# A chunked state-space scan: skip input added in the output's bank by TensorE, rows of summed decays from a rounded table

## The edit

The sums of the decays of all heads are made once, as a table of 32 rows x 512, by four matmuls. The table is cut into three rounded parts (high, middle, low), which lie on 96 partitions, and a selection matrix made of three identity blocks has a column for each row; in the scan one matmul with a broadcast column of it writes what four matmuls wrote before, and adds the parts. The skip input (scaled by L1939) is multiplied with the identity into the output's bank, and the output's products accumulate onto it, each now 64 columns wide where six of eight were 128 wide. GpSimd's add is gone, and its product with silu(z) reads what VectorE or ScalarE moved out of the bank.

```diff
+        self.ARr, self.SMr = (put("r_" + n, n, F32R) for n in (..., "AR", "SM"))
+        self.sel = M.SMr[:, at + 32:at + 64]
+        self.rest, self.mid = M.scr[0][0:32, :], M.ARr[0:32, 20992:21504]
+        self.rows = M.ARr[:, 22528:23040]
...
 def decay_dve(q, M, O, n):
+    e.tensor_tensor(O.selt, M.IDN[:, 0:32], M.IDN[:, 32:64], ALU.add)...
+    e.tensor_tensor(O.sel, O.selt, M.IDN[:, 64:96], ALU.add)...
+    yield
+    q.wait_ge("c_pl", n, 23)
+    q.wait_ge("dr_a", n, "hi")
+    e.tensor_tensor(O.rest, M.ps("dr_p", n)[0:32, :], O.rows[0:32, :].bitcast(F32),
+                    ALU.subtract).then_inc(*q.up("dr_d", n, "rest"))
+    yield
+    q.wait_ge("dr_a", n, "mid")
+    e.tensor_tensor(O.rows[64:96, :], O.rest, O.mid.bitcast(F32), ALU.subtract).then_inc(*q.up("dr_d", n, "lo"))
...
 def decay_act(q, M, O, n):
+    yield
+    q.wait_ge("dr_p", n)
+    q.e.copy(O.rows[0:32, :], M.ps("dr_p", n)[0:32, :]).then_inc(*q.up("dr_a", n, "hi"))
+    yield
+    q.wait_ge("dr_d", n, "rest")
+    q.e.copy(O.mid, O.rest).then_inc(*q.up("dr_a", n, "mid"))
+    q.wait_ge("dr_a", n, "mid")
+    q.e.copy(O.rows[32:64, :], O.mid.bitcast(F32)).then_inc(*q.up("dr_a", n, "at"))
...
 def decay_pe(q, M, O, n, ring):
+    for y in range(4):
+        mm = q.e.matmul(M.banks[b][0:32, y * P:(y + 1) * P], O.AA.rearrange("p (j y) -> p j y", y=4)[:, :, y], M.TRI,
+                        start=True, stop=True)
+    mm.then_inc(*q.up("dr_p", n))
...
 def ssd_pe(q, M, O, n):
+    q.wait_ge("dr_a", n, "at")
+    q.wait_ge("dr_d", n, "lo")
...
-                for y in range(4):
-                    k = h8 + hh * 4 + y
-                    mm = e.matmul(M.banks[b][:, y * P:(y + 1) * P], O.AA[:, k:k + 1].broadcast_to((P, P)), M.TRI,
-                                  start=True, stop=True)
-                mm.then_inc(*q.up("s_br", x, hh))
+                j = h8 // 4 + hh
+                e.matmul(M.banks[b][:, :], O.sel[0:96, j:j + 1].broadcast_to((96, P)), O.rows[0:96, :], start=True,
+                         stop=True).then_inc(*q.up("s_br", x, hh))
...
+            q.wait_ge("s_g", x1, "xk")
+            e.matmul(M.banks[b0][:, :], M.IDN, O.XS[:, c, g * 512:(g + 1) * 512], start=True, stop=False)
...
-                    ys = slice(hx * 64, hx * 64 + (128 if y < 3 else 64))
+                    ys = slice(hx * 64, hx * 64 + 64)
                     mm = e.matmul(M.banks[b0][:, ys], M.scr[(2 * x1 + i) % 4][:, y * P:(y + 1) * P], O.xd[x1 % 3][:, ys],
-                                  start=True, stop=True)
+                                  start=False, stop=(hx == 3))
...
 def ssd_pool(q, M, O, n):
-        xs, y = O.XS[:, c, g * 512:(g + 1) * 512], O.y[x % 3]
-        q.wait_ge("s_d" if c else "s_a", x, "y")
-        q.wait_ge("s_g", x, "xk")
-        e.tensor_tensor(y, y, xs, ALU.add).then_inc(*q.up("s_g", x, "y"))
+        y = O.y[x % 3]
         zz = O.Z[:, c, g * 512:(g + 1) * 512]
         q.wait_ge("z_a", n, 3, 3)
-        q.wait_ge("s_g", x, "y")
+        q.wait_ge("s_d" if c else "s_a", x, "y")
         e.tensor_tensor(zz, zz, y, ALU.mult).then_inc(*q.up("s_g", x, "z"))
```

More of the change, by code:

```diff
@@ L131, in __init__ @@
             put("f_" + n, n, F32) for n in ("H", "X", "W", "AR", "CP", "RP", "KC", "WR", "SM", "SP"))
-        self.Xr, self.WS, self.ARr = (put("r_" + n, n, F32R) for n in ("X", "WS", "AR"))
+        self.Xr, self.WS, self.ARr, self.SMr = (put("r_" + n, n, F32R) for n in ("X", "WS", "AR", "SM"))
         self.banks = [ctx.enter_context(nc.psum_tensor(f"ps{i}", [P, 512], F32)) for i in range(8)]
@@ L1695, in __init__ @@
         self.dtT = M.scr[4][0:32, :]
+        at = M.small
+        self.selt, _ = M.sm(32), M.sm(32)
+        self.sel = M.SMr[:, at + 32:at + 64]
+        self.rest, self.mid = M.scr[0][0:32, :], M.ARr[0:32, 20992:21504]
+        self.rows = M.ARr[:, 22528:23040]
 def by8(x):
@@ L1723, in decay_dve @@
     e.tensor_tensor(O.ED, M.ps("dc_p", n)[:, 128:256], O.AC, ALU.subtract).then_inc(*q.up("dc_d", n, "ed"))
+    e.tensor_tensor(O.selt, M.IDN[:, 0:32], M.IDN[:, 32:64], ALU.add).then_inc(*q.up("dr_d", n, "sel0"))
+    q.wait_ge("dr_d", n, "sel0")
+    e.tensor_tensor(O.sel, O.selt, M.IDN[:, 64:96], ALU.add).then_inc(*q.up("dr_d", n, "sel"))
+    yield
[6 more added lines that the diff above has]
+    e.tensor_tensor(O.rows[64:96, :], O.rest, O.mid.bitcast(F32), ALU.subtract).then_inc(*q.up("dr_d", n, "lo"))
 def decay_act(q, M, O, n):
@@ L1773, in decay_pe @@
     q.e.matmul(M.banks[b][:, 128:256], M.ONE, O.AA, start=True, stop=True).then_inc(*q.up("dc_p", n))
+    b, old = M.take(("dr_p", n), ring.next(), ("dr_d", n, "rest"))
+    if old:
+        q.wait_ge(*old)
+    for y in range(4):
+        mm = q.e.matmul(M.banks[b][0:32, y * P:(y + 1) * P], O.AA.rearrange("p (j y) -> p j y", y=4)[:, :, y], M.TRI,
+                        start=True, stop=True)
+    mm.then_inc(*q.up("dr_p", n))
     yield
```

## What the kernel has to compute

```python
def ssd_chunked_scan(x, a, b_in, c_in):
    '''Mamba-2 SSD. x: (B, S, H, P) already multiplied by dt, a: (B, S, H) = dt * A,
    b_in, c_in: (B, S, G, N) shared by the H/G heads of a group.
    h_t = exp(a_t) h_{t-1} + x_t b_t^T,  y_t = h_t c_t.'''
    acum = jnp.cumsum(a.reshape(bsz, nc, C_CHUNK, groups, rep), axis=2)
    seg = jnp.exp(jnp.where(tri, acum[:, :, :, None] - acum[:, :, None, :], -jnp.inf))
    cb = jnp.einsum('bnlgd,bnsgd->bnlsg', cc, bc)
    y_diag = jnp.einsum('bnlsgr,bnsgrp->bnlgrp', cb[..., None] * seg, xc)
    ...
    return (y_diag + jnp.moveaxis(y_off, 0, 1)).reshape(bsz, seq, heads, p)
# around it: y = scan + d_skip * xs;  y = rmsnorm of groups(y * silu(z));  out = y @ w_out
```

## The kernel as it stood

| | |
|---|---|
| measured time, median of 3 (lowest to highest) | 3768.68 us (3764.7 to 3769.16) |
| the profiled execution's own time, its span | 3769.82 us, 3767.8 us |
| TensorE matmul, weight load | 3615.6 us (96%), 3044.8 us (81%) |
| VectorE | 1652.9 us (44%) |
| ScalarE | 1403.9 us (37%) |
| GpSimd | 303.6 us (8%) |
| mean granted clock of TensorE | 0.986 |

### One profiled run, no edit

How to read it: one execution, slowest core, us unless ns; L and a number is a source line. 1 busy time by engine, 2 the same in 40 slices (tenths; PEclk the granted TensorE clock), 3 DMA queues, 4 the chain that set the end, 5 groups by cost and what they waited for, 6 DMA issues and landing times.

```text
span 3767.8 us, 44977 instructions
## 1 busy us (share of the span) xinstructions
PE 3615.6 (96%) x18716; PEld 3044.8 (81%) x18716; DVE 1652.9 (44%) x2741; ACT 1403.9 (37%) x2457; POOL 303.6 (8%) x278
## 2 busy tenths in 40 slices
PE   7999998999999999999899999888999998899999
PEld 6888877888888888878788888777888877688887
DVE  3332456543324332654843324675433347653332
ACT  3322464342324222544642224355422244543221
POOL 0000003300000000003700000130000002200000
PEclk9999999999999999999999999999999999899999
DMA  4332311023233332321023322210223322003332
GB/s 136 96 95 95 92 54 48 12 93 98 95 98 99 95 97 88 96 86 56 29 84 110 97 95 86 58 45 1 90 95 95 101 69 63 23 23 101 95 97 88
DMA packets 235978, 299.30 MB, mean 79 GB/s; under 512 B 10240, under 2 KB 180352, under 8 KB 235776
## 3 DMA queue, kind: packets, MB, share of 16 engines
q1 hardware_dynamic: 235632, 295.71, 25.1%
q10 hardware_dynamic: 144, 0.72, 0.1%
HBM read 294.29 MB, written 2.10 MB: 79 GB/s over the span
## 4 chain that ended last, share of the span: by engine, by line
PE 69%; issue 16%; DVE 8%; ACT 5%; POOL 2%; DMA 0%; SPq 0%; DVEq 0%; ACTq 0%; POOLq 0%
PE ps L334 11%; PE ps L335 11%; PE ps L336 11%; PE ps L373 6%; PE ps L375 5%; PE ps L374 5%; PE ps L603 3%; PE ps L604 3%; PE ps L605 3%; PE ps L1195 2%; PE ps L885 1%; PE ps L920 1%; PE ps L667 1%; PE ps L669 1%; PE ps L668 1%
## 5 line engine op out<-in xcount | busy, mean ns | idle before, releaser
L279 DVE TENSOR_TENSOR r_WS<-f_W,r_WS 128x1024 fp32r<-128x1024 f32 (+2 forms) x561 | 656.3, 1209 | 485.4 <-ACT r_WS L270 485.3
L334 PE MATMUL ps<-r_X,r_WS 128*128 128x512 f32 x2208 | 863.3, 391 | 5.3 <-DVE f_AR L821 2.3
L336 PE MATMUL ps<-r_X,r_WS 128*128 128x512 f32 x2208 | 859.6, 389 | 0.0
L335 PE MATMUL ps<-r_X,r_WS 128*128 128x512 f32 x2208 | 859.2, 389 | 0.0
L270 ACT CAST r_WS<-f_W 128x1024 fp32r<-128x1024 f32 (+2 forms) x561 | 548.9, 1026 | 384.1 <-DMA f_W<-in_ffn_w_down 203.7
L334 PEld LDWEIGHTS ps<-r_X,r_WS 128*128 128x128 f32 x2208 | 414.6, 188 | 91.5 <-DVE f_AR L821 3.1
L336 PEld LDWEIGHTS ps<-r_X,r_WS 128*128 128x128 f32 x2208 | 414.5, 188 | 86.5
L335 PEld LDWEIGHTS ps<-r_X,r_WS 128*128 128x128 f32 x2208 | 414.7, 188 | 84.4
L748 DVE TENSOR_TENSOR f_AR<-ps,f_AR 128x512 f32<-128x512 f32 x132 | 91.3, 691 | 801.7 <-PE ps L336 760.5
L735 ACT CAST r_AR<-f_AR 128x512 fp32r<-128x512 f32 x132 | 81.9, 621 | 801.6 <-DVE f_AR L748 801.6
L373 PE MATMUL ps<-r_WS,r_AR 128*128 128x512 f32 x688 | 268.7, 390 | 1.3 <-DVE r_AR L1483 1.3
(11 more groups left out here) (367 smaller groups left out, 5071.7 us busy)
## 6 DMA issues: line engine op xcount, KB each, us to landing
f_W<-in_ffn_w_gate SPq DMA_DIRECT2D x88, 512.0 KB, 3.5
f_W<-in_ffn_w_up SPq DMA_DIRECT2D x88, 512.0 KB, 3.5
f_W<-in_ffn_w_down SPq DMA_DIRECT2D x88, 512.0 KB, 3.7
f_W<-in_w_gate_up SPq DMA_DIRECT2D x88, 512.0 KB, 3.5
f_W<-in_w_down SPq DMA_DIRECT2D x44, 512.0 KB, 3.8
f_W<-in_odd_w_in SPq DMA_DIRECT2D x40, 512.0 KB, 3.6
f_W<-in_even_w_in SPq DMA_DIRECT2D x24, 512.0 KB, 3.6
f_W<-in_w_in SPq DMA_DIRECT2D x20, 512.0 KB, 3.6
```

What stands on the lines that cost most here:

```text
L279: q.e.tensor_tensor(l, M.raw_of(t), h.bitcast(F32), ALU.subtract).then_inc(*q.up("w_lo", t))
L334: q.e.matmul(bank, wh[:, k - k0, js], x[0][:, k, :], start=(k == 0), stop=False)
L335: q.e.matmul(bank, wh[:, k - k0, js], x[1][:, k, :], start=False, stop=False)
L336: mm = q.e.matmul(bank, wl[:, k - k0, js], x[0][:, k, :], start=False, stop=(k == nk - 1))
```

## On the chip

About level: a run takes 0.26% less time than it did.

The changed kernel takes 3759.11 us (median of 11 runs) against 3768.16 us of the kernel before (11 runs): ratio 0.9974, 95% interval 0.9966 to 0.9982, so 9.8 us less by the ratio, faster by an interval that stays below 1. The profiled execution of the changed kernel took 3759.11 us, its span is 3757.3 us, 10.5 us shorter than before's.

What follows compares the result with a forecast made beforehand. The prediction took GpSimd to limit the scan until VectorE is full at the end, with VectorE's idle time bounding the gain. Sum: 10 + 1.3 - 1, about 10.5 us less, 3758 us, range 3750 to 3765.

Steps and rivals of the forecast that it cites:

- The add on GpSimd: Scan before VectorE is full: nine adds, 14 us, leave GpSimd; VectorE can give at most 13.9 us idle; 10 us gained.
- The end of the scan: Last stretch of the scan, VectorE full at 20.38 of 21 us: GpSimd isn't the limit, its gain is worth nothing.
- The first rows: First step's row products: 1.80 us on the chain become two products of 0.23 us, 1.3 us sooner.
- the table, predicted 1 us against: Ahead of the scan: four products on TensorE cost about 1 us; cutting on VectorE and ScalarE hides beside the projections.
- What TensorE has to do: Scan: row products fall from 32.9 to 7.4 us, identity product adds 17.5; TensorE does 8 us less, stays behind.
- The rival, that the clock falls: Early in the scan TensorE's clock falls to half, its products take twice as long and bind: 3785 us; slower 0.07.

## Afterwards

### Why the prediction was right, and what it left out

The main cause is GpSimd's add of the skip input, which stood on the path: with the add left out and nothing else changed the kernel took 0.9971 of the time before (0.9959 to 0.9982), 10.9 us less, and the whole change gave 9.8 us (0.9974, 0.9966 to 0.9982). The prediction was about 10.5 us less (10 + 1.3 - 1, exactly 10.3), 3758 us; measured 3759.11 us. In what follows the scan's 16 steps are counted from 0, and a step is marked by the start of GpSimd's last operation in it, the output's product with silu(z).

**The add on GpSimd, predicted 10 us.** The reasoning was that nine adds of 1.56 us, 14 us, go from the stretch in which GpSimd was full, and that VectorE, which keeps all of its work, can give no more than its idle time there, 13.9 us. The 10 itself was chosen below this bound, and no row gave it: that it came so close is in part luck. Measured: with the add left out, step 0's product comes 10.83 us after the scan's start in place of 12.20, 1.4 us sooner, and the eight steps behind it take 44.2 instead of 52.2 us, both with the change and with the add left out. Together 9.3 us. The argument from idle time holds: in these eight steps VectorE is busy 38.87 us before and 38.77 us in the changed kernel, and its idle time falls from 13.3 to 5.5 us.

But VectorE stopped the rest in a part of the steps only (us between the products of two steps):

| steps | before | the change | add left out | chain of waits of the changed kernel |
|---|---|---|---|---|
| 0 to 3 | 20.86 | 15.92 | 15.93 | TensorE, then VectorE from 1775.8 us |
| 3 to 5 | 11.89 | 11.83 | 11.84 | VectorE |
| 5 to 8 | 19.46 | 16.47 | 16.48 | GpSimd to 1807.6 us, then ScalarE |

From step 3 to step 5, where VectorE is the chain with 5.91 us a step, nothing was gained: GpSimd has one scaling less to do there and took 5.95 us a step with the add. The gain came from the three steps ahead, 4.9 us, and the three behind, 3.0 us. In those three GpSimd is the chain again. Its three adds of 1.7 us are gone, but the four operations that are left took 4.66 us a step on the chain before, and 5.59 and 5.52 us in the two steps that lie on the changed kernel's chain (scalings of up to 1.46 us where they took 1.0). So in these steps GpSimd itself set the pace and not VectorE; why its operations became longer was not tested by a run.

**The end of the scan, predicted nothing.** From step 8 on the kernel before took 43.2 us and the changed one 42.5: 0.7 us. VectorE was full there already, busy 41.71 of the 43.2 us.

**The first rows, predicted 1.3 us, and the table, predicted 1 us against.** With the table alone step 0's product comes 10.96 us after the scan's start in place of 12.20, 1.2 us sooner. The table's four matmuls take 1.02 us ahead of the scan, and the changed kernel's scan starts at 1757.35 instead of 1756.41 us, 0.9 us later. So these two nearly cancel: the table alone made no difference (0.9997, 0.9988 to 1.0006). Cutting it into parts on ScalarE and VectorE did not show. The four terms as measured, 9.3 + 0.7 + 1.2 - 0.9 = 10.3 us, nearly make up the 10.5 us by which the profiled span is shorter.

**What TensorE has to do.** The prediction said that TensorE does about 8 us less in all and stays behind the others. By the distances on the chain the 8 row matmuls of a step go from 1.79 to 0.47 us and the identity product adds 0.86, 0.46 us less a step or 7.4 us in 16. A middle step with identity product and old rows is 6.37 us of TensorE, so the changed one needs 6.37 - 1.32 = 5.05 us, under VectorE's 5.91. That held in the middle and at the end, but not at the start: from 1763.7 to 1775.8 us the chain of the changed kernel lies on TensorE, nearly 12 us, and there the prediction's sentence was wrong. What it took for a small balance is what makes the change whole: with the skip input on TensorE and the rows made as before, TensorE is the chain without a gap for 60 us, and the gain is 5.7 us (0.9985, 0.9976 to 0.9994) instead of 9.8. In the profiles the table makes the scan 107.6 - 106.1 = 1.5 us shorter alone and 103.8 - 96.3 = 7.5 us beside the identity product, and costs about 1 us ahead of it; the measured times, 9.8 - 5.7 = 4.1 us, show less, but their intervals are wide enough for both. Narrowing the output products from 128 to 64 columns brought nothing: sixteen records, 8 products, take 1.73 us in both forms in a chain where nothing else waits.

**The rival, that the clock falls.** It was feared that with less work TensorE's granted clock falls early in the scan, its products bind, and the kernel takes 3785 us (a price for which the prediction gave no sum). The clock did fall, for some 6 us: it was granted 0.80 from 1763 to 1766 and 0.63 from 1766 to 1769, where the kernel before had 1.00, and TensorE had been busy 1.41 of the 3 us from 1760 to 1763, against 1.75 before. One state product took 1.71 us in place of 0.86. From 1769 on it was 1.00 again through the middle steps, so TensorE did not bind for long. The two other kernels with the old rows (add left out, skip by TensorE) were granted 1.00 there, the one with the table alone 0.74 from 1761 to 1766. The price is small: C·B, rows, state and identity products of that step took 1768.94 - 1764.82 = 4.12 us where the same four of the next step took 2.47, 1.65 us more, and the eight steps from step 0 on still took the same 44.2 us as in the kernel without the add, whose clock did not fall there. Late in the scan the clock fell in both kernels, to 0.50 from 1844 to 1848 before and to 0.51 from 1836 to 1840 in the changed one, while the chain lay on VectorE.

**Why VectorE's step is 5.9 us.** VectorE's scaling of the state takes 1.33 us where its add to the state takes 0.69, on the same 128 x 512 values (before, VectorE's timeline):

```profile
1772.73 0.69 DVE L1893 TENSOR_TENSOR f_X<-f_X,f_SM 128x512 f32<-128x512 f32 x1 [0.65 <-PE ps L1812]
...
1784.93 1.33 DVE L1893 TENSOR_TENSOR f_X<-f_X,f_SM 128x512 f32<-128x512 f32 x1
1786.37 0.69 DVE L1896 TENSOR_TENSOR f_X<-ps,f_X 128x512 f32<-128x512 f32 x1
```

The scaling reads two operands in SBUF and took 0.69 us once (it started 0.01 us ahead of a GpSimd scaling, which then took 1.58 us) and 1.33 as a rule; the add reads one of its two from a bank and takes 0.69 every time. The products of the exponentials with C·B (L1914, two operands in SBUF) took 0.69 us while GpSimd stood idle before 1767.2, and 1.19 in the mean. The Trainium skill's page "SBUF — State Buffer", section "Who interferes with whom", has the rule for this: a VectorE instruction with two inputs in SBUF contends with a GpSimd instruction that reads SBUF, and one with at most one such input, outside the two-port modes, does not. The trace agrees, with 1.33 against 0.69 us. In the changed kernel the same scaling took 0.68 us at 1835.15, while GpSimd stood idle from 1832.8 to 1838.1:

```profile
1835.15 0.68 DVE L1927 TENSOR_TENSOR f_X<-f_X,f_SM 128x512 f32<-128x512 f32 x1
```

No run here took GpSimd's other work away, so what VectorE's middle step would be without it was not measured. Taking the add away did not shorten these operations in the middle steps; GpSimd's three remaining ones follow each other there with 1.37 us of idle time at most.

### What to carry to other kernels

When an operation is moved from a full engine to one that looks free, count each engine's work for one step and see which is next: here 6.5 us on GpSimd, 5.9 on VectorE and 5.5 on TensorE lay so close that the move alone gave 5.7 us, the relief of the receiving engine alone nothing that the interval shows, and both together 9.8. An operation taken off the limiting engine is worth the distance to the next limit and not its own length, and this has to be counted step by step: an add took 1.56 us, and leaving it out gave 1.6 us a step in the first three steps, nothing in the next two, where VectorE was as long as GpSimd, and 1.0 us in the three behind, where GpSimd's remaining operations became longer.

### What the runs showed of the hardware

A matmul of unrounded float32 whose moving side is 64 columns wide took as long as one of 128: 1.73 us for 8 on the chain, whether all were 64 wide or six of them 128, 0.22 us each, where 512 columns took 0.86 us. One rounded product of 96 x 128 by 512 columns took 0.235 us and replaced four of 0.22 us. VectorE's product of two operands in SBUF, 128 x 512 values, took 0.68 us with GpSimd idle and 1.33 us as a rule beside it. And the granted clock fell where TensorE's work had become only a little thinner: ahead of the two halves of its first output products it waited 1.59 and 0.51 us in the changed kernel and was granted 0.80 and then 0.63 of the full clock, so part of the time at 1.2 GHz; in the kernel before it waited 1.25 and 0.46 us there and kept 2.4 GHz.
